# Masks of both attentions: added to the scores in PSUM by VectorE, in place of mask matmuls by TensorE

## The diff under test

The mask matmuls are dropped (two for each block, one a map). `maximum` first adds the mask to the scores where they lie in PSUM, and waits for that addition on its own engine before the reduction. In the first attention the addition covers the last 128 columns of both maps (256 elements a row) in every block; in the second it covers all w columns of both maps (256, 512, 768, 1024 elements). The mask stays bf16 in SBUF.

```diff
@@ scores (first attention), TensorE
-                    pe.matmul(bank[:, c, 0:w], qq[...], kk[...], start=True, stop=False)
-                for c in range(2):
-                    last = pe.matmul(bank[:, c, P * i:w], ident_b, msk[:, M_TRI:M_TRI + P], start=False, stop=True)
+                    last = pe.matmul(bank[:, c, 0:w], qq[...], kk[...], start=True, stop=True)
                 last.then_inc(ps_full, 1)
@@ scores2 (second attention), TensorE
-                    pe.matmul(bank[:, c, 0:w], qq2[...], kk2[...], start=True, stop=False)
-                for c in range(2):
-                    last = pe.matmul(bank[:, c, 0:w], ident_b, msk[:, M_UNI + T - w:M_UNI + T], start=False, stop=True)
+                    last = pe.matmul(bank[:, c, 0:w], qq2[...], kk2[...], start=True, stop=True)
                 last.then_inc(ps_full, 1)
@@ VectorE
-            def maximum(use, w, i, s):
+            def maximum(use, w, i, s, mask=None):
 
                 bank = ps_ready(dve, use)
+                if mask is not None:
+                    at, n = mask
+                    part = bank[:, :, w - n:w]
+                    added = msk[:, at:at + n].rearrange("p (o k) -> p o k", o=1).broadcast_to([P, 2, n])
+                    link(tt_(part, part, added, ALU.add))
                 put(dve.tensor_reduce(s[:, i % 2, 0:2], bank[:, :, 0:w], AX.X, ALU.max, negate=True), maxed)
@@ its calls, blocks i = 0 to 3
-                    maximum(("s", g, i), P * (i + 1), i, soft)
+                    maximum(("s", g, i), P * (i + 1), i, soft, (M_TRI, P))
-                    maximum(("p", g, i), P * (i + 1), i, soft2)
+                    maximum(("p", g, i), P * (i + 1), i, soft2, (M_UNI + T - P * (i + 1), P * (i + 1)))
```

More of the change, by code:

```diff
@@ L718, in scores @@
                     r = slice(64 * c, 64 * c + 64)
-                    pe.matmul(bank[:, c, 0:w], qq[r, h % 2, P * i:P * i + P], kk[r, h % 2, 0:w], start=True, stop=False)
-                for c in range(2):
-                    last = pe.matmul(bank[:, c, P * i:w], ident_b, msk[:, M_TRI:M_TRI + P], start=False, stop=True)
+                    last = pe.matmul(bank[:, c, 0:w], qq[r, h % 2, P * i:P * i + P], kk[r, h % 2, 0:w], start=True, stop=True)
                 last.then_inc(ps_full, 1)
@@ L898, in scores2 @@
                     r = slice(64 * c, 64 * c + 64)
-                    pe.matmul(bank[:, c, 0:w], qq2[r, j % 2, P * i:P * i + P], kk2[r, j % 2, 0:w], start=True, stop=False)
-                for c in range(2):
-                    last = pe.matmul(bank[:, c, 0:w], ident_b, msk[:, M_UNI + T - w:M_UNI + T], start=False, stop=True)
+                    last = pe.matmul(bank[:, c, 0:w], qq2[r, j % 2, P * i:P * i + P], kk2[r, j % 2, 0:w], start=True, stop=True)
                 last.then_inc(ps_full, 1)
@@ L1845, in _ @@
                 if attends:
-                    maximum(("s", g, 0), P, 0, soft)
-                    maximum(("s", g, 1), 2 * P, 1, soft)
+                    maximum(("s", g, 0), P, 0, soft, (M_TRI, P))
+                    maximum(("s", g, 1), 2 * P, 1, soft, (M_TRI, P))
                     combine(g, 0)
@@ L1866, in _ @@
                 if attends:
-                    maximum(("s", g, 2), 3 * P, 2, soft)
-                    maximum(("s", g, 3), 4 * P, 3, soft)
+                    maximum(("s", g, 2), 3 * P, 2, soft, (M_TRI, P))
+                    maximum(("s", g, 3), 4 * P, 3, soft, (M_TRI, P))
                 if h < HEADS:
@@ L2000, in _ @@
                 if g >= 0:
-                    maximum(("p", g, 0), P, 0, soft2)
-                    maximum(("p", g, 1), 2 * P, 1, soft2)
+                    maximum(("p", g, 0), P, 0, soft2, (M_UNI + T - P, P))
+                    maximum(("p", g, 1), 2 * P, 1, soft2, (M_UNI + T - 2 * P, 2 * P))
                     if g == 0:
@@ L2014, in _ @@
                         gr_out(2)
-                    maximum(("p", g, 2), 3 * P, 2, soft2)
-                    maximum(("p", g, 3), 4 * P, 3, soft2)
+                    maximum(("p", g, 2), 3 * P, 2, soft2, (M_UNI + T - 3 * P, 3 * P))
+                    maximum(("p", g, 3), 4 * P, 3, soft2, (M_UNI + T - 4 * P, 4 * P))
                     combine2(g, 2)
```

## What the kernel has to compute

```python
def diff_attention(q, k, v, lam):          # first block
    ...
        s = jnp.einsum('bqhcd,bkhcd->bhcqk', qblk, k).astype(jnp.float32) * scale
        mask = kpos[None, :] <= qpos[:, None]
        s = jnp.where(mask, s, neg)
        p = jax.nn.softmax(s, axis=-1)
        a = p[:, :, 0] - lam * p[:, :, 1]
        return jnp.einsum('bhqk,bkhe->bqhe', a.astype(v.dtype), v)

def dilated_branch(q, k, v, window, dilation):   # second block, for (128,1), (512,4), (2048,16)
    ...
    valid = (dist >= 0) & (dist <= span) & ((blk > 0) | (kj >= span))
    s = jnp.where(valid, s, -jnp.inf)
    mx = jnp.max(s, axis=-1, keepdims=True)
    p = jnp.exp(s - mx)
    den = jnp.sum(p, axis=-1)
    ...
```

## Baseline

| | |
|---|---|
| median of 3 runs | 1425.12 us (1423.58 to 1425.16) |
| span of the profiled execution | 1422.5 us |
| TensorE (PE) busy | 1400.5 us, 98% of the span |
| ScalarE (ACT) busy | 832.1 us, 58% |
| VectorE (DVE) busy | 691.5 us, 49% |
| stretch of the first attention, 180 to 400 us: PE, DVE, ACT busy | 215.36, 160.20, 155.19 of 220 us |
| stretch of the second, 885 to 1005 us: PE, DVE, ACT busy | 117.31, 79.86, 68.88 of 120 us |
| granted TensorE clock in both stretches | 1.00 |
| chain of waits that ended last | PE 94%, DVE 3%, ACT 2%, DMA 1% |

### Profiler output for the unedited kernel

How to read it: one execution, slowest core, us unless ns; L and a number is a source line. 1 busy time by engine, 2 the same in 40 slices (tenths; PEclk the granted TensorE clock), 3 DMA queues, 4 the chain that set the end, 5 groups by cost and what they waited for, 6 DMA issues and landing times.

```text
span 1422.5 us, 18300 instructions
## 1 busy us (share of the span) xinstructions
PE 1400.5 (98%) x6694; PEld 1117.6 (79%) x6698; DVE 691.5 (49%) x1211; ACT 832.1 (58%) x1169; POOL 197.9 (14%) x230
## 2 busy tenths in 40 slices
PE   7999999999999999999999999999999999999998
PEld 5887877777778888888888877777788888888885
DVE  6992477877633455554154155757464301212124
ACT  7546566776755656665365467555756655535442
POOL 1211100100111111111111111110101111111110
PEclk9999999999999999999999999999999999999999
DMA  9995976566579888888888996764667898888972
GB/s 299 210 199 154 219 169 141 131 156 141 118 195 220 192 190 195 187 198 197 195 197 182 217 235 149 162 136 104 148 148 165 194 207 181 200 198 178 207 160 85
DMA packets 81540, 254.76 MB, mean 179 GB/s; under 512 B 16688, under 2 KB 17840, under 8 KB 81456
## 3 DMA queue, kind: packets, MB, share of 16 engines
q0 software_dynamic: 32400, 117.98, 45.9%
q1 hardware_dynamic: 47616, 132.50, 31.5%
q10 hardware_dynamic: 1440, 3.15, 0.6%
HBM read 128.03 MB, written 3.41 MB: 92 GB/s over the span
## 4 chain that ended last, share of the span: by engine, by line
PE 94%; DVE 3%; ACT 2%; DMA 1%; issue 0%; DVEq 0%; ACTq 0%
PE pg L545 27%; PE pg L547 27%; PE pg L546 27%; PE ps L719 2%; PE py L797 1%; PE ps L899 1%; PE ps L909 1%; ACT pairs_r L1187 1%; DMA w_lo<-w_raw 1%; PE py L919 1%; PE ps L721 0%; ACT kq_raw L1188 0%; DVE acc L1493 0%; DVE pairs L1493 0%; PE px L618 0%
## 5 line engine op out<-in xcount | busy, mean ns | idle before, releaser
L545 PE MATMUL pg<-x_hi,w_hi 128*128 128x512 f32 x1088 | 429.2, 394 | 0.0
L547 PE MATMUL pg<-x_hi,w_lo 128*128 128x512 f32 x1088 | 424.0, 390 | 0.0
L546 PE MATMUL pg<-x_lo,w_hi 128*128 128x512 f32 x1088 | 423.3, 389 | 0.0
L514 POOL DMA_DIRECT2D w_lo<-w_raw x225 | 194.2, 863 | 1187.4 <-ACT w_lo L1026 1136.1
L1025 ACT ACTIVATE w_hi<-w_raw 128x1024 fp32r<-128x1024 f32 x222 | 233.4, 1051 | 103.5 <-PE pg L547 100.5
L545 PEld LDWEIGHTS pg<-x_hi,w_hi 128*128 128x128 f32 x1088 | 204.3, 188 | 43.2 <-issue 1.6
L547 PEld LDWEIGHTS pg<-x_hi,w_lo 128*128 128x128 f32 x1088 | 204.2, 188 | 43.3
L546 PEld LDWEIGHTS pg<-x_lo,w_hi 128*128 128x128 f32 x1088 | 204.4, 188 | 42.6 <-issue 1.0
L1026 ACT ACTIVATE w_lo<-w_raw 128x1024 fp32r<-128x1024 f32 x222 | 232.2, 1046 | 0.0
L545 PE MATMUL pg<-act_hi,w_hi 128*128 128x512 f32 x432 | 168.2, 389 | 0.5 <-DMA w_lo<-w_raw 0.5
L547 PE MATMUL pg<-act_hi,w_lo 128*128 128x512 f32 x432 | 168.1, 389 | 0.0
(11 more groups left out here) (355 smaller groups left out, 1708.6 us busy)
## 6 DMA issues: line engine op xcount, KB each, us to landing
w_raw<-weights SPq DMA_DIRECT2D x226, 512.0 KB, 4.8
w_lo<-w_raw POOLq DMA_DIRECT2D x225, 512.0 KB, 5.9
kq_rot<-kq_raw SPq DMA_DIRECT2D x64, 64.0 KB, 4.0
hid<-x SPq DMA_DIRECT2D x4, 512.0 KB, 5.5
hid<-x ACTq DMA_DIRECT2D x8, 256.0 KB, 5.3
out<-hid SPq DMA_DIRECT2D x8, 256.0 KB, 2.2
u_dram<-hid SPq DMA_DIRECT2D x4, 256.0 KB, 5.6
pairs<-u_dram SPq DMA_DIRECT2D x8, 128.0 KB, 7.6
```

What stands on the lines that cost most here:

```text
L514: pool.dma_start(w_lo[:, s], w_raw[:, s], accum_op=ALU.add).then_inc(lo_in[s], 16)
L545: pe.matmul(bank[:], wh, xh(k), start=n == 0, stop=False)
L546: pe.matmul(bank[:], wh, xl(k), start=False, stop=False)
L547: last = pe.matmul(bank[:], wl, xh(k), start=False, stop=n == len(ks) - 1)
```

## Expected

TensorE was taken to bound both attentions on average, VectorE and ScalarE close behind. First attention 0, second about +4 us, less about 1 us of surviving savings: +3 us, 1428 us, range 1420 to 1434.

## Timing with the edit

The edit cost 0.62% of the run time.

| | before | after |
|---|---|---|
| median, 4 runs each | 1424.35 us | 1433.01 us (1432.47 to 1434.44) |
| ratio | | 1.0062, 95% interval 1.0050 to 1.0074 |
| span of the profiled execution | 1422.5 us | 1430.6 us |
| PE, DVE, ACT busy | 1400.5, 691.5, 832.1 us | 1392.7, 719.4, 830.9 us |

The changed kernel is 8.7 us slower, outside the run-to-run scatter and inside the range forecast (1420 to 1434), but well over twice the forecast's distance: +3 us was forecast, to 1428. TensorE is 7.8 us less busy and VectorE 27.9 us more.

A forecast was written before the change was run, and what follows sets the result against it.

The forecast's parts named there:

- a slowdown of over 0.2%: Whole kernel: one of three outcomes, chance 0.45; within 0.2% had 0.33 and faster by over 0.2% had 0.22.
- TensorE's gain, forecast as at most 12.7 us: Both attentions: dropped mask matmuls free TensorE of at most 6.7 us in the first and 6.0 us in the second.
- The forecast's strongest rival: VectorE's queue has more room than read, TensorE keeps most of 12.7 us: about 1415 us; faster by over 0.2%: 0.22.
- VectorE's additions, forecast as about 27 us: Between scores and probabilities: 32 additions at 0.42 us and 16 at 0.82 us, sized by VectorE's maxima over the same scores.
- First attention, forecast as zero: Per head, rotated q comes late, scores start about 0.3 us later; the other half gives 0.3 us back: 0 us.
- First pair of the second attention, forecast as +3.3 us: That pair is bound by VectorE, so its four additions, 3.3 us, go onto the end.
- The other pairs, forecast as +0.3 us each net: Second attention, other pairs: additions of blocks 2 and 3, about 2 us, use up mask time saved and slack.
- Less about 1 us of savings that survive: Final sum: about 1 us of savings is taken off the second attention's about +4 us, giving +3 us.

## Looking back

### Why the prediction was right in direction and short in size

The main cause of the 8.7 us is that the additions were put on VectorE between the scores and the probabilities, where in the first pair of the second attention VectorE has no gap. From that pair's first maximum to its last probabilities VectorE was idle for 0.15 us before the change, against 3.1 to 3.4 us in each of the other three pairs. That pair alone grew by 5.05 us (32.87 to 37.92), and with the additions made in it alone the kernel took 1430.17 us against 1424.28. The forecast of +3 us had the right sign and the right place; the measured +8.7 us stayed inside its range of 1420 to 1434 because the range was wide, and a slowdown of over 0.2% had been given a chance of 0.45.

**TensorE's gain, forecast as at most 12.7 us: about right as a sum, partly by luck, and hardly collected.** The forecast priced a block's two mask matmuls at 0.21 us for 128 columns, from the starts in one place, and at 0.11 us more for each further 128, so 6.7 us in the first attention and 6.0 in the second. Measured by leaving them out, the four of two neighbouring blocks held TensorE for about 0.50 us in the first attention, some 8 us in all. In the second they held it for 0.54 us (blocks 0 and 1) and 0.69 us or a little more (blocks 2 and 3), about 5 us in all. So the first was priced too low and the second too high. With both the mask matmuls and the additions left out the kernel took 1414.76 us, 10.0 us less than before. The stretches of that trace show 5.02 us in the first attention, 3.78 us in pairs 1 to 3 of the second and none in pair 0, which was bound by VectorE already. The forecast's strongest rival, that VectorE has room for the additions and the time falls to about 1415 us, gives the time of this kernel, which has no additions; with them VectorE had not the room.

**VectorE's additions, forecast as about 27 us: right.** 27.1 us, 432 ns for 256 elements and 1232 ns for 1024, 8 ns longer than maxima of the same size. The slope is (1232 - 432) / 768 = 1.04 ns an element, that of the maxima too ((1224 - 424) / 768). The Trainium skill, page "VectorE: DVE Perf Modes", section "The perf-mode tier table", lists a `tensor_tensor` with any operand in PSUM in the 1x mode, and `tensor_reduce` in that mode everywhere. The equal slopes here, with a bf16 mask as the addition's second operand, agree.

**First attention, forecast as zero: right mechanism, the term 1.15 us short.** The step was that the rotated q becomes the late one, the scores start 0.3 us later in that half of a head, and the other half gives 0.3 us back. The first half did what was said: from the scores of block 2 to the next head's first scores it took 15.75 us instead of 15.40, with TensorE waiting 1.21 us for that q. The other half gave back only 0.10 us (10.61 to 10.51). Two things moved there. The mask matmuls of its two blocks were worth 0.50 us (it took 10.11 us in the kernel with these two blocks alone masked by VectorE). But the scores of block 1 now waited for VectorE's copy of earlier transposes, which stands right behind the late q: they started 0.63 us behind those of block 0, where 0.33 us is enough when nothing waits. The forecast had counted what one late instruction delays and not what stands behind it in the same queue. That the place decides is shown by the kernel in which only query blocks 0 and 1 were masked by VectorE and blocks 2 and 3 by matmuls: their additions fall where VectorE had idled (its waits for the transposes behind them fell from 27.3 to 18.4 us over the attention), TensorE's waits stayed as before, and the kernel was 4.0 us faster than before (1420.78 against 1424.77, ratio 0.9973, 0.9963 to 0.9984).

**First pair of the second attention, forecast as +3.3 us: right for the additions, 1.6 us missed.** Its four additions last 0.43, 0.70, 0.97 and 1.23 us, 3.33 us, with gaps 3.46, and they went onto the end whole. With the additions in the second attention alone the pair grew by 3.45 us. In the whole change it grew by 5.05 us because TensorE's granted clock fell to half (0.50, the 1.2 GHz level) behind its waits of 1.18 and 1.74 us. The last transposes and the projection tile behind them took 1.33 + 6.74 us where they take 0.82 + 5.65 at full clock (2.4 GHz): 1.60 us. The forecast had no such term. With the additions in the second attention alone the clock fell earlier in the pair, where TensorE had to wait for VectorE anyway, and cost nothing; so the 1.60 us depend on where the fall lands, and what decides that is not shown. With the additions in the first attention alone the median rose by 1.04 us, in the second alone by 5.33. Of the 2.3 us that the sum lacks to the 8.7 this term would be 1.6. The Trainium skill, page "TensorE: Matmul & The Clock Gate", section "Part 1: The HAM clock gate", describes a clock that is gated to half by default and released by activity. By that rule TensorE's added idling can cost clock as well as time, 5.05 us here where the additions alone give 3.46; the traces agree, 1.00 with the single 0.70 us wait of before, 0.50 behind the longer ones. With no masks at all a wait of 1.24 us left it at 1.00.

**The other pairs, forecast as +0.3 us each net: about 0.52 each.** With additions in these three alone the traces gave 0.52, 0.51 and 0.52 us, and the kernel took 1425.70 against 1424.28 us. The additions ate VectorE's slack and the 1.2 to 1.3 us that the mask matmuls were worth. The forecast charged only those of blocks 2 and 3; in pairs 1 and 2 TensorE waited 0.39 us for the probabilities of blocks 0 and 1 too, beside 1.1 us for those of 2 and 3, where it had waited for none.

**"Less about 1 us of savings that survive": not seen.** Each stretch grew; no saving was left over. That step rested on no row. With the 1.6 us of clock, the 1.15 us of the first attention and 0.65 us in the other pairs it makes up nearly all of the difference between the forecast of +3 and the +7.75 us in the attentions. The rest of the measured 8.7 us lies outside the attentions, in stretches that scatter by 0.9 and 2.1 us from trace to trace.

### What to carry to other kernels

Work moved off the busiest engine is paid at the place where it lands: list, for each consumer that waits, when the producing queue reaches its result and when it is needed, and count also what stands behind the delayed instruction in that queue. One operation can be taken over by the less busy engine where that engine idles and left where it was elsewhere; here two blocks of four in one attention gave 4.0 us and all of them in both cost 8.7. Look for the one iteration that differs from its neighbours (here the pair in which VectorE also runs a recurrence and had 0.15 us of idle time instead of over 3), since an average over the loop hides it.

### What the runs showed of the hardware

TensorE's clock fell to half in the first pair of the second attention in all three traces of kernels with additions in that pair, each time behind waits of 0.9 to 1.7 us for VectorE (0.50 at 917 to 920 after the whole change, 0.50 at 903 to 906 with the second attention's additions alone, 0.57 over 916 to 920 us with those of pair 0 alone) and in none of the five without. Without masks at all, waits of 1.24 and 0.69 us in the same pair left it at 1.00. The same fall cost 1.60 us where TensorE was the bound behind it, and nothing where it still had to wait for VectorE, so the price of a clock fall depends on where it lands. Two of these kernels run the same instructions in this attention and had the same first waits, and the clock fell at different places, so the waits listed do not alone say where it falls.

The cost of the mask matmuls, which read bf16, did not grow with their columns as their durations in the timeline suggest. Those of two blocks with 128 columns each cost 0.50 to 0.55 us, measured by leaving them out, where twice the distance from the start of one block's mask matmuls to the next matmul had suggested 0.42 us. Those of the two blocks with 384 and 512 columns together cost 0.69 us, measured the same way, where the forecast had 0.96.
